# Batching exponentials and logarithms on ScalarE in a list scheduler, with finer dependency pieces and later state stores

## The diff under test

- `ex1`, `ex2` and `ex3` label their three ScalarE operations with a group. In the context mixer (C) and in latent tile 7 (D) a group is a channel block: four jobs (two tiles, two directions) in C, two jobs in D. In the other latent tiles a group is two neighbouring channel blocks of one direction.
- The scheduler starts no operation of a group until the first Exp of every member is ready. Once one operation of a group is placed on ScalarE, and until the last one is, it places no operation of another group there, nor one that needs a table other than the one of Exp and Ln (Silu, Gelu, Tanh); Square, Copy, Identity and the norms' Ln and Exp may pass.
- The first Exp also claims the buffer BB that the job's later steps write.
- `GR` falls from 128 to 32: dependencies are noted in pieces of 32 bytes, and tiles are placed at multiples of 32 bytes.
- The two stores of the final context states (`stf`, `stb`) also depend on the tile SQ, into which the norms write their squares.

```diff
@@ -16,7 +16,7 @@
 NJ = DFF // 128
 NT = 10
 EPS = 1e-6
-GR = 128
+GR = 32
 DMABW = 270000.0
 SWITCH_BIAS = 6.0
 
@@ -53,6 +53,9 @@
         self.last_w = {}
         self.readers = {}
         self.now = 0.0
+        self.grp = None
+        self.first = False
+        self.groups = {}
 
     def add(self, eng, emit, reads=(), writes=(), dma=False, dur=0.1, tbl=None, cost=0.0, vbs=()):
         i = len(self.ops)
@@ -81,7 +84,14 @@
             rd[k] = []
         for v in vbs:
             v.left += 1
-        self.ops.append(dict(eng=eng, emit=emit, dma=dma, deps=deps, dur=dur, tbl=tbl, cost=cost, vbs=vbs, t=self.now, i=i))
+        g = self.grp if eng == "act" and tbl is not None else None
+        if g is not None:
+            n = self.groups.setdefault(g, [0, 0])
+            n[1] += 1
+            if self.first:
+                n[0] += 1
+        self.ops.append(dict(eng=eng, emit=emit, dma=dma, deps=deps, dur=dur, tbl=tbl, cost=cost, vbs=vbs, t=self.now, i=i,
+                             grp=g, first=g is not None and self.first))
 
     def schedule(self, nbanks, lat, dma_lat, switch, bias):
         ops = self.ops
@@ -97,9 +107,32 @@
         free = {e: 0.0 for e in self.ENG}
         dma_free = 0.0
         tbl = None
+        lock = None
+        groups = self.groups
+        grt = {g: 0.0 for g in groups}
+
+        def unlock(i):
+            g = ops[i]["grp"]
+            if g is not None and ops[i]["first"]:
+                groups[g][0] -= 1
+                grt[g] = max(grt[g], rt[i])
+            ready[ops[i]["eng"]].append(i)
+
+        def at(e, i):
+            g = ops[i]["grp"]
+            if g is not None:
+                if groups[g][0]:
+                    return None
+                if lock is not None and g != lock:
+                    return None
+                return max(free[e], rt[i], grt[g])
+            if lock is not None and e == "act" and ops[i]["tbl"] is not None and not (ops[i]["tbl"] & 4):
+                return None
+            return max(free[e], rt[i])
+
         for i in range(n):
             if left[i] == 0:
-                ready[ops[i]["eng"]].append(i)
+                unlock(i)
         banks = [(0.0, j, None) for j in range(nbanks)]
         order = []
         newpos = {}
@@ -112,7 +145,9 @@
             for e in self.ENG:
                 for i in ready[e]:
                     op = ops[i]
-                    t = max(free[e], rt[i])
+                    t = at(e, i)
+                    if t is None:
+                        continue
                     if op["eng"] == "pe":
                         o = len(opens(op))
                         if o:
@@ -123,12 +158,13 @@
                     if best is None or k < best:
                         best = k
             if best is None:
-                raise RuntimeError("the banks are all held")
+                raise RuntimeError("the banks are all held", lock, [(ops[i]["eng"], ops[i]["t"], ops[i]["grp"], ops[i]["tbl"], i) for e in self.ENG for i in ready[e]][:12])
             t0, e = best
             pick = None
             for i in ready[e]:
                 op = ops[i]
-                if max(free[e], rt[i]) > t0:
+                t = at(e, i)
+                if t is None or t > t0:
                     continue
                 if e == "pe":
                     o = len(opens(op))
@@ -144,6 +180,9 @@
             op = ops[i]
             ready[e].remove(i)
             dur = op["dur"]
+            if op["grp"] is not None:
+                groups[op["grp"]][1] -= 1
+                lock = op["grp"] if groups[op["grp"]][1] else None
             if op["tbl"] is not None:
                 both = op["tbl"] & tbl if tbl is not None else op["tbl"]
                 if not both:
@@ -173,7 +212,7 @@
                 if rt[j] < end + lat:
                     rt[j] = end + lat
                 if left[j] == 0:
-                    ready[ops[j]["eng"]].append(j)
+                    unlock(j)
         for p, i in enumerate(order):
             newpos[i] = p
         out = []
@@ -394,7 +433,7 @@
         TSET = {AF.Silu: 1, AF.Tanh: 3, AF.Gelu_apprx_tanh: 2, AF.Exp: 4, AF.Ln: 4, AF.Square: 7, AF.Copy: 7, AF.Identity: 7,
                 AF.Sigmoid: 8, AF.Sin: 1}
 
-        def act(out, in_, func, bias=None, scale=None, accum=None):
+        def act(out, in_, func, bias=None, scale=None, accum=None, claim=()):
             def emit(e):
                 kw = {}
                 if bias is not None:
@@ -404,7 +443,7 @@
                 if accum is not None:
                     kw["accum_out"] = accum
                 return e.activation(out=out, in_=res(in_), func=func, **kw)
-            P.add("act", emit, ks(in_, bias, scale), ks(out, accum), dur=0.17 + 0.00085 * cols(out) + (0.1 if bias is not None else 0.0),
+            P.add("act", emit, ks(in_, bias, scale), ks(out, accum, *claim), dur=0.17 + 0.00085 * cols(out) + (0.1 if bias is not None else 0.0),
                   tbl=TSET[func], vbs=vbs(in_))
 
         def tt(eng, out, in0, in1, op):
@@ -714,20 +753,27 @@
             W = j["W"]
             stt(j["ti"][:, 0:W], j["ti"][:, 0:W], 1.0, j["xc"], ALU.add, ALU.mult)
 
-        def ex1(pl, j):
+        def ex1(pl, j, g):
             W, dc = j["W"], j["dc"]
             A = j["th"][:, 0:W]
-            act(A, A, AF.Exp, bias=L4[:, dc:dc + 1], scale=L4[:, dc:dc + 1])
             j["bb"] = pl.get("BB")
+            P.grp, P.first = g, True
+            act(A, A, AF.Exp, bias=L4[:, dc:dc + 1], scale=L4[:, dc:dc + 1], claim=(j["bb"][:, 0:W],))
+            P.grp, P.first = None, False
+            j["g"] = g
             stt(j["bb"][:, 0:W], A, 0.99999994, A, ALU.min, ALU.mult)
 
         def ex2(j):
             B = j["bb"][:, 0:j["W"]]
+            P.grp = j["g"]
             act(B, B, AF.Ln, bias=ONEC[:, 0:1], scale=-1.0)
+            P.grp = None
 
         def ex3(j):
             B = j["bb"][:, 0:j["W"]]
+            P.grp = j["g"]
             act(B, B, AF.Exp, bias=LNH[:, 0:1], scale=0.5)
+            P.grp = None
 
         def bx(j):
             W = j["W"]
@@ -1043,6 +1089,10 @@
         st_xa("sp", 8, XG[0])
         J = {}
 
+        def GF(p, c):
+            return c // 2
+
+
         def c_front(c):
             w, o = wx_slice(PC, c, True)
             for T in (T8, T9):
@@ -1062,7 +1112,7 @@
 
         def c_e1(c):
             for j in jobs(c):
-                ex1(PC, j)
+                ex1(PC, j, ("C", c))
 
         def c_e2(c):
             for j in jobs(c):
@@ -1149,7 +1199,7 @@
 
                 def fe1(p, c):
                     j = J[(p, c, 0)]
-                    ex1(PF, j)
+                    ex1(PF, j, (p, GF(p, c), 0 if (p, c, 1) not in J else 1))
                     ex2(j)
                     ex3(j)
                 for c in range(8):
@@ -1208,14 +1258,15 @@
         for c in range(8):
             t0 = 36 + 22 * c
             sides += [(t0, lambda c=c: d_front(c)), (t0 + 7, lambda c=c: d_gates(c)), (t0 + 10, lambda c=c: d_each(c, ix)),
-                      (t0 + 12, lambda c=c: d_each(c, lambda j: ex1(PD, j))), (t0 + 13, lambda c=c: d_e2(c)), (t0 + 17, lambda c=c: d_scan(c))]
+                      (t0 + 12, lambda c=c: d_each(c, lambda j: ex1(PD, j, ("D", c)))), (t0 + 13, lambda c=c: d_e2(c)), (t0 + 17, lambda c=c: d_scan(c))]
         sides += final_sides(8, XG[0], RS[0], 205, 228, 231, 233, 1.6)
         sides += final_sides(9, XG[1], RS[1], 243, 244, 249, 252, 1.6)
         sides += [(255, lambda: ld_xa(7, XG[0])), (324.5, lambda: ld_hm(6))]
         sides += norm_sides(7, 2, XG[0], RS[1], XM, 334, 339, 344, 346, 2.2)
         weave(main, sides)
-        st("pool", stf_d[:, :], STF[:].rearrange("p a b -> p (a b)"))
-        st("pool", stb_d[:, :], STB[:].rearrange("p a b -> p (a b)"))
+        for d_, s_ in ((stf_d, STF), (stb_d, STB)):
+            P.add("pool", lambda e, d_=d_, s_=s_: e.dma_start(out=d_[:, :], in_=s_[:].rearrange("p a b -> p (a b)")),
+                  ks(s_[:], SQ[:]), (), dma=True, dur=0.9, cost=0.1)
 
         HFB = {}
 
```

## What the kernel has to compute

```python
def rg_lru(x, h0, w_r, b_r, w_i, b_i, lam, reverse):
    r = sigmoid(blockdiag(x, w_r) + b_r)
    i = sigmoid(blockdiag(x, w_i) + b_i)
    log_a = (LRU_C * r) * log_sigmoid(lam)
    a = exp(log_a)
    mult = sqrt(maximum(-expm1(2.0 * log_a), 0.0))
    bx = mult * (i * x)
    a_cum, b_cum = associative_scan(_lru_combine, (a, bx), reverse=reverse)
    return a_cum * h0 + b_cum

def trunk_layer(x, cond, h0_f, h0_b, p):
    x = x + 0.5 * g1 * swiglu(modulate(x, norm1, sh1, sc1), ff1)
    y, hf, hb = mixer(modulate(x, norm2, sh2, sc2), h0_f, h0_b, p)
    x = x + g2 * y
    x = x + 0.5 * g3 * swiglu(modulate(x, norm3, sh3, sc3), ff2)
    return x, hf, hb          # then rms_norm(x, norm_f)

def mixer(h, h0_f, h0_b, p):
    xr, gr, u, v, ga, gb = split(h @ w_in)
    xr = centred_dwconv(xr, conv_w, conv_b)
    y_rnn = gelu(gr) * (rg_lru(xr, forward) + rg_lru(xr, backward))
    y_g = chunk_gmlp(gelu(u), gelu(v), gmlp_norm, w_s, b_s)
    return (sigmoid(ga) * (y_rnn @ w_br) + sigmoid(gb) * (y_g @ w_bg)) @ w_out
```

## Where the time went without the edit

| | before |
|---|---|
| time, median of 3 runs (lowest to highest) | 4108.69 us (4107.36 to 4109.65) |
| profiled execution: its time, and its span on the slowest core | 4108.88 us, 4107.4 us |
| TensorE busy (matmul) | 3800.4 us, 93% |
| ScalarE busy | 2078.5 us, 51% |
| VectorE busy | 1882.8 us, 46% |
| chain of work that ended last, by engine | PE 83%, ACT 6%, DVE 4%, issue 4%, DMA 3% |

### One profiled run, no edit

How to read it: one execution, slowest core, us unless ns; L and a number is a source line. 1 busy time by engine, 2 the same in 40 slices (tenths; PEclk the granted TensorE clock), 3 DMA queues, 4 the chain that set the end, 5 groups by cost and what they waited for, 6 DMA issues and landing times.

```text
span 4107.4 us, 51563 instructions; the slowest of 8 cores (4093.0 to 4107.4 us)
## 1 busy us (share of the span) xinstructions
PE 3800.4 (93%) x17952; PEld 1703.7 (41%) x17952; DVE 1882.8 (46%) x3036; ACT 2078.5 (51%) x2910; POOL 205.0 (5%) x383
## 2 busy tenths in 40 slices
PE   4898776899999999999998999999999999999988
PEld 2343332344444444444443444444444444444433
DVE  2123765435655656553454354352535435253532
ACT  4116873336756766664744544545355453535621
POOL 0000000000000000000000000000000000000000
PEclk9999888999999999999999999999999999999999
DMA  9786445755566566568546355454645646464543
GB/s 209 149 188 171 93 95 165 232 192 182 192 230 210 180 218 216 200 200 212 147 124 225 128 169 200 157 217 151 222 151 179 200 155 219 151 221 151 174 144 118
DMA packets 114073, 733.06 MB, mean 178 GB/s; under 512 B 14325, under 2 KB 14485, under 8 KB 52890
## 3 DMA queue, kind: packets, MB, share of 16 engines
q1 hardware_dynamic: 80362, 548.06, 39.6%
q0 software_dynamic: 33456, 181.70, 18.2%
HBM read 663.88 MB, written 139.49 MB: 196 GB/s over the span
## 4 chain that ended last, share of the span: by engine, by line
PE 83%; ACT 6%; DVE 4%; issue 4%; DMA 3%; POOL 0%; DVEq 0%; ACTq 0%; POOLq 0%; SPq 0%
PE PS L390 81%; ACT L406 2%; DMA WR<-w_mod 1%; DVE TMP L423 1%; ACT TMP L406 1%; DMA WR<-w_gu 1%; PE PS L898 1%; PE PS L894 1%; ACT HM L406 1%; DVE CTI L737 1%; ACT CBB L406 1%; ACT RS L406 0%; DMA WR<-s_gu 0%; ACT SQ L406 0%; ACT VN L406 0%
## 5 line engine op out<-in xcount | busy, mean ns | idle before, releaser
L390 PE MATMUL PS<-XM,WR 128*128 128x512 bf16 x6592 | 1493.3, 382 | 67.9 <-ACT HM L406 26.2
L390 PEld LDWEIGHTS PS<-XM,WR 128*128 128x128 bf16 x6592 | 647.1, 98 | 862.8 <-issue 101.0
L406 ACT ACTIVATE TMP<-PS 128x512 f32<-128x512 f32 x680 | 398.1, 596 | 776.7 <-PE PS L390 773.5
L390 PE MATMUL PS<-H,WR 128*128 128x512 bf16 x3520 | 766.0, 379 | 17.2 <-DVE H L411 11.5
L411 DVE TENSOR_TENSOR H<-TMP,PS 128x512 bf16<-128x512 f32 x440 | 301.7, 686 | 893.4 <-PE PS L390 801.5
L390 PE MATMUL PS<-HM,WR 128*128 128x512 bf16 x2752 | 638.3, 385 | 15.1 <-ACT HM L406 7.9
L406 ACT ACT_TABLE_LOAD x416 | 533.7, 1283 | 207.9 <-PE PS L390 147.8
L390 PEld LDWEIGHTS PS<-H,WR 128*128 128x128 bf16 x3520 | 342.9, 98 | 436.5 <-issue 25.5
L390 PE MATMUL PS<-YG,WR 128*128 128x512 bf16 x1856 | 425.3, 381 | 15.6 <-DVE YG L411 12.5
L390 PEld LDWEIGHTS PS<-HM,WR 128*128 128x128 bf16 x2752 | 271.0, 99 | 346.2 <-issue 35.2
L406 ACT ACTIVATE SQ<-XG 128x2048 bf16<-128x2048 f32 x78 | 148.3, 1907 | 377.4 <-DVE XG L423 306.2
(11 more groups left out here) (166 smaller groups left out, 2685.6 us busy)
## 6 DMA issues: line engine op xcount, KB each, us to landing
WR<-s_gu SPq DMA_DIRECT2D x176, 1024.0 KB, 5.6
WR<-s_wd SPq DMA_DIRECT2D x128, 704.0 KB, 4.6
WR<-s_f SPq DMA_DIRECT2D x64, 1024.0 KB, 6.1
WR<-w_gu POOLq DMA_DIRECT2D x22, 1024.0 KB, 11.8
s_gu<-WR SPq DMA_DIRECT2D x22, 1024.0 KB, 15.6
XG<-XA SPq DMA_DIRECT2D x10, 2048.0 KB, 10.9
XG<-xin SPq DMA_DIRECT2D x9, 2048.0 KB, 12.7
WR<-w_mod POOLq DMA_DIRECT2D x18, 1024.0 KB, 16.7
```

The lines of the kernel that those rows point to most:

```text
L390: ins = e.matmul(o, lhsT=l, rhs=rh, start=(start and i == 0), stop=(stop and i == n - 1))
L406: return e.activation(out=out, in_=res(in_), func=func, **kw)
```

## A guess before measuring

TensorE was taken to bound nearly the whole kernel, leaving its idle time to win: 28 us of waits, 5 us of clock, 5 us forward, 2 us backward, 0 for stores, so 4108.7 - 40, say 4069 us, range 4025 to 4114.

## On the chip

Run time went down by 1.5%.

The changed kernel takes 0.9848 of the time before (95% interval 0.9828 to 0.9867): about 62 us less, 4046 us against 4108 us. In three of the six runs of the changed kernel, the profiled one among them, one die (four of the eight cores) ran slower at a lower clock; times are therefore of the other runs, and rows of after are of core 5, on the other die (span 4043.9 us; before, core 5 had 4100.9 us, so on this core the gain is 57 us).

What follows compares the result with a forecast made beforehand.

Steps and rivals of the forecast that it cites:

- false dependencies: Forward tiles: fewer loads and fewer false dependencies together give about 5 us.
- The context mixer would give most of the gain: Context mixer: about 28 us of TensorE's waits go, plus 5 us of matmul time lost to the lower clock.
- Twelve exponentials and logarithms per channel block, kept together: Context mixer's first half: keeping them together drops well over half of about 46 us of table loads, about 30 us.
- A table load costs its time in this stage: Context mixer: TensorE's three longest waits stand behind ScalarE, whose table loads take a quarter of its busy time.
- Which waits would shrink: Context mixer: of TensorE's waits for ZB (24.2 us), CXCB (20.8) and TMP (20.1), together 65.1, about 28 us go.
- Forward tiles 5 us and backward tiles 2 us faster: Latent tiles: fewer loads and false dependencies give about 5 us in the forward tiles; the backward tiles give 2 us.
- The strongest way to the other side: Latent tiles: locked batches add a stall of about 2 us in each of 15, giving about 4139 us; slower 0.16.
- The state stores, forecast 0: Stores of the final context states: they move off nobody's path, so gain 0.

## Afterwards

### Why the prediction was right on the time and wrong on the cause

The main cause of the 62 us is the 32-byte dependency pieces of the recurrence's scratch tiles. These tiles are 2080 bytes long and follow one another without a gap; 2080 is 16 pieces of 128 bytes and a quarter, so most neighbours shared a piece and the scheduler saw an operation on one job as dependent on the neighbour's job. With the shared pieces the first Exp of the third and of the fourth job in a context batch each started 0.1 us after VectorE's product on the job before; with 32-byte pieces, and no groups, those of the first batch's four jobs ran in a row. With fine pieces for those tiles alone, and no groups, the kernel took 0.9814 of the time before (0.9797 to 0.9832); with fine pieces for everything else it took 0.9997 (0.9985 to 1.0008). 2080 bytes are 65 pieces of 32 bytes exactly. The prediction was right on the time by a cause that it had nearly left out: false dependencies stand in it for part of 5 us in the forward tiles. Groups with 128-byte pieces were not run, so what groups would gain by themselves is open.

- **The context mixer would give most of the gain (forecast 33 us of 40).** Right in place, a little small: on one core 428 us became 386, 42 us, of which 33.5 us were TensorE's idle time and 8.5 us its busy time at a higher granted clock (0.85 to 0.90).
- **"Twelve exponentials and logarithms per channel block, kept together, should drop well over half of" the loads.** This is the step that failed. Loads in the mixer did fall from 55 to 18 (70.6 to 23.1 us), but the groups weren't needed: with the finer pieces alone they fell to 29 and the mixer took 373 to 375 us on the same core, less than the 386 us with groups. Once the jobs were independent, the scheduler lined up the four Ln and the four last Exp of most batches without groups; that its bias against another table does this is likely, but was not tried.
- **A table load costs its time in this stage.** Right for loads in the middle of a locked batch: with the order kept and 24 loads and 18 tiny Tanh put in there, ScalarE was busy for 34.4 us more and the mixer took 35 us longer. As a rule for the stage it fails: 29 loads went with 375 us, 18 with 386 us. The Trainium skill (ScalarE: Activation LUTs, section "What ACT_TABLE_LOAD costs") gives about 1283 ns for the load and, with a drain, about 2.66 us for a switch. The trace agrees on the 1283 ns; by 2.66 us the 24 loads would be 64 us (an estimate from that page), and 35 us were measured, so here a switch cost little more than the load itself.
- **Which waits would shrink.** Of TensorE's waits for the tiles ZB, CXCB and TMP, 65.1 us, 28 us were forecast to go, all three being put down to ScalarE. 29.6 us went, so the sum was right. CXCB fell from 20.8 to 0.5 us and TMP from 20.1 to 8.9 us. ZB didn't shrink (24.2 to 26.1 us): VectorE releases it, with a product behind the last block's scans, and it stayed between 23.9 and 27.8 us in every kernel here, with 18 to 55 loads in the mixer.
- **Latent tile 7's stage was left out of the sum.** It gave 18 us (391 to 373 us), and this too is the finer pieces of the scratch tiles: 373 us with those alone, 392 us with fine pieces for everything else. Its groups added nothing: 30 loads with them and 43 without gave 373 and 373 to 374 us.
- **Forward tiles 5 us and backward tiles 2 us faster.** Neither is shown. On one core the forward tiles took 1137 us before, 1141 us after, 1135 us with the same groups and loads put back into the mixer, and 1135 us without groups; the cores of one kernel differ there by as much (1134 to 1140 us without groups). The backward tiles took 1829 us before, 1827 us after and 1826 us with fine pieces for everything but the scratch tiles, which otherwise changed nothing. Loads in the forward tiles fell from 128 to 74 with groups, and that gained nothing measurable.
- **The strongest way to the other side, that locked batches keep Silu, Gelu and Tanh off ScalarE and stall the latent tiles.** The stall shows, but in the context mixer and not in the latent tiles. With groups the mixer took 385 to 388 us on twelve cores of two kernels, without them 372 to 377 us on all sixteen cores of two others: about 11 us. With groups TensorE waited 7.1 us there for the gates' Tanh (CTI); without them it has no such wait. The lock, the claim of BB and the later state stores came together in both kernels with groups, so which of them costs this was not separated. On the whole time the cost is likely and not shown: the kernels without groups took 4031 to 4037 us, and 4064 us in one run, the changed one about 4046 us; they weren't timed against each other in one comparison, and the intervals of their ratios touch (0.9797 to 0.9832 and 0.9828 to 0.9867).
- **The state stores, forecast 0.** Not tried alone; the kernels with fine pieces, no groups and the stores as before lost nothing by them.

### What to carry to other kernels

Where a program derives its own dependencies from address ranges, the size of the piece has to divide the size of tiles that lie side by side, or independent jobs become a chain; look for an engine that waits on work of a neighbouring buffer it never reads. Don't judge an order by its count of table loads: over the kernel 483 loads ran as fast as 236 or faster, and in the context mixer 29 ran faster than 18. What counts is whether the engine that sets the pace waits behind a load, and its own waits show that. And when a change has several parts, a run of each part alone is cheap against a wrong story: here the finer pieces alone gave the whole gain, and the part that gave the change its name added nothing to them.

### What the runs showed of the hardware

An Exp right after a Tanh needed no table load of its own: 18 Tanh put among Ln and Exp caused 24 loads and not 36. Each load took 1283 ns, in every stage and kernel. In the context mixer TensorE's granted clock was lower where TensorE was idle for longer: 0.85 with 110 us idle of 428 and with 100 us idle of 421, 0.90 with 66 us idle of 375 and with 76 us idle of 386. At these clocks the same matrix products took 318.0, 320.7, 309.1 and 309.5 us.
